# A diffusion backbone step on one core: prompt and sample tokens as two streams after the first mixer

### Which function is being tuned?

```python
def peer(xm, wq, k1, k2, u_tab, v_tab):          # xm: T x 1024
    q = (xt @ wq).reshape(T, 8, 2, 128)
    s1 = jnp.einsum('thd,hnd->thn', q[:, :, 0], k1)
    s2 = jnp.einsum('thd,hnd->thn', q[:, :, 1], k2)
    v1, i1 = lax.top_k(s1, 16)
    v2, i2 = lax.top_k(s2, 16)
    # the 16 best of the 256 sums v1 + v2 give 16 experts eid per token and head, gate = softmax
    ub = jnp.take(u_tab, eb, axis=0)
    act = jax.nn.gelu(jnp.einsum('td,thkd->thk', xb, ub))
    vb = jnp.take(v_tab, eb, axis=0)
    return jnp.einsum('thk,thkd->td', gb * act, vb)

def reference(...):
    for l in range(2):
        # mod_*: 6 vectors per stream from the conditioning vectors c_ctx and c
        op, st = mixer(pre_mod(xp, norm1_g[l], ...), p, zeros)      # RG-LRU, then GLA
        os_, _ = mixer(pre_mod(xs, norm1_g[l], ...), p, cached)     # GLA: sample grid in column order
        xp = xp + mod_p[2] * op
        xs = xs + mod_s[2] * os_
        xp = xp + mod_p[5] * peer(pre_mod(xp, norm2_g[l], ...), *pp)
        xs = xs + mod_s[5] * peer(pre_mod(xs, norm2_g[l], ...), *pp)
    return rmsnorm(xp), rmsnorm(xs), new_state_rglru, new_state_gla
```

### What was edited?

The blocks of both layers become one list of 48: 16 sample blocks and 8 prompt blocks of layer 0, then 16 sample and 8 prompt blocks of layer 1. The GLA mixer, with the norms around it, is written once as a stream and run twice: for the 256 sample tokens during blocks 16 to 21, for the 128 prompt tokens during blocks 24 to 37. Each step of it has a position, a quarter of a block; `| 3` puts all of them at the last quarter, so that about ten steps of the sample stream stand behind the 16 rows of one block. VectorE executes the steps three quarters later in its own order than the other engines. The prompt stream uses PSUM banks 0 and 1, the sample stream 2 to 7. The experts of the eight prompt blocks of layer 0 are picked during its sample blocks. GLA weights go through two slabs and are loaded for each stream, as are the query weights of layer 1. There are 12 buffers for v rows instead of 16; the last block is not split any more, and the first tile's queries no longer go ahead of the others. Memory is laid out anew.

```diff
-US, VS, DS = 8, 16, 8
...
+US, VS, DS = 8, 12, 8
+QUARTERS = [range(4 * q, 4 * q + 4) for q in range(4)]
...
+BLOCKS = []
+for _l in range(DEPTH):
+    BLOCKS += [(_l, _h, _t) for _h in range(PH) for _t in (1, 2)] + [(_l, _h, 0) for _h in range(PH)]
+NBLK = len(BLOCKS)
+SKEW = 3
...
+class Stream:
+
+
+    def __init__(self, tag, w, a, n, rot, rot_end):
+        self.tag, self.w, self.a, self.n = tag, w, a, n
+        self.nt, self.nch = n // P, n // CH
+        self.G = 512 // n
+        self.ng = C // self.G
+        self.steps = 3 if w else 2
...
+        self.stages = [("acc", 0)] + [("t", i) for i in range(self.ng)] + [("n", 0), ("n1", 0), ("n2", 0), ("z", 0)]
+        self.stages += [("l", i) for i in range(self.ng)] + [("q", i) for i in range(self.ng)] + [("ls", 0)]
+        self.stages += [("v", i) for i in heads] + [("cs", 0)] + [("g", i) for i in range(self.ng)] + [("e", 0), ("k3", 0)]
+        self.stages += [("kt", i) for i in range(2 * self.nt)] + [("at", i) for i in range(self.nt)]
+        self.stages += [(step[0], int(step[1])) for step in plan] + [("w", i) for i in range(self.ng)]
+        self.stages += [("n", 1), ("n1", 1), ("n2", 1)] + [("x", i) for i in range(2 * self.nt)]
+        self.final = [("acc", 1)] + [("T", i) for i in range(self.ng)] + [("n", 2), ("y", 0)]
...
+STREAMS = [Stream("P", 0, 0, TP, (0, 1), (0, 1)), Stream("S", 1, TP, TS, (2, 3, 4, 5, 6, 7), (2, 3, 4, 5))]
+PROMPT, SAMPLE = STREAMS
+JOINT = 2
+COST = {"t": 1, "n": 5, "n1": 4, "n2": 4, "z": 5, "l": 2, "q": 7, "ls": 6, "v": 7, "cs": 5, "g": 7, "e": 3, "k3": 6, "kt": 3,
+        "at": 4, "u": 4, "o": 5, "m": 4, "w": 7, "x": 2, "acc": 2, "T": 1, "y": 2}
+
+
+def spread(w, stages, first, end):
+
+    total = sum(COST[s[0]] for s in stages)
+    at, out = 0.0, []
+    for s in stages:
+        out.append((first + int(at / total * (end - first)) | 3, w, s[0], s[1]))
+        at += COST[s[0]]
+    return out
+
+
+_plan = []
+for _h in range(2, PH):
+    _plan += [(4 * (2 * _h - 3), JOINT, "pq", _h), (4 * (2 * _h - 3) + 1, JOINT, "ps", _h)]
+_plan += [(8, 1, "wal", 0)]
+_plan += spread(1, SAMPLE.stages, 64, 86)
+_plan += [(87, 1, "pq", 0), (87, 1, "ps", 0), (88, 1, "pq", 1), (89, 1, "ps", 1)]
+for _h in range(2, PH):
+    _plan += [(4 * (24 + 2 * _h - 3), 1, "pq", _h), (4 * (24 + 2 * _h - 3) + 1, 1, "ps", _h)]
+_plan += [(96, 0, "wal", 0)] + spread(0, PROMPT.stages, 96, 150)
+_plan += [(151, 0, "pq", 0), (151, 0, "ps", 0), (153, 0, "pq", 1), (154, 0, "ps", 1)]
+for _h in range(2, PH):
+    _plan += [(4 * (37 + _h), 0, "pq", _h), (4 * (37 + _h) + 2, 0, "ps", _h)]
+_plan += spread(1, SAMPLE.final, 160, 172)
+_plan += [(4 * NBLK - 1, 0, s, i) for s, i in PROMPT.final]
+STAGES = [[(w, s, i) for p, w, s, i in _plan if p == pos] for pos in range(4 * NBLK)]
+QUERY_AT = {JOINT: 0, 1: PH, 0: 2 * PH}
...
+        LOADS = []
+        for pos in range(4 * NBLK):
+            for w, name, i in STAGES[pos]:
+                if name in ("q", "g", "w"):
+                    per = STREAMS[w].G // 2
+                    base = {"q": 0, "g": 8, "w": 12}[name]
+                    LOADS += [(w, name, i, base + i * per + j) for j in range(per)]
+                elif name == "v":
+                    LOADS += [(w, name, i, 4 + i)]
+                elif name == "pq":
+                    LOADS += [(w, name, i, None)]
+        GLAB = [(w, name, i, m) for w, name, i, m in LOADS if m is not None]
+        GLAB_AT = {(w, m): k for k, (w, name, i, m) in enumerate(GLAB)}
...
+            def mixer_slab(k):
+
+                w, name, i, m = GLAB[k]
+                src, n = (gla_w_out[0], m - 12) if m >= 12 else (gla_w_in[0, :, 0:3 * D], m)
+                if k >= 2:
+                    uw, uname, ui, um = GLAB[k - 2]
+                    sp.wait_ge(sem(STREAMS[uw].tag + "mm"), STREAMS[uw].k[uname, ui] + 1)
+                sp.dma_start(glab[k % 2], src.rearrange("(c p) n -> p c n", p=P)[:, :, n * SW:(n + 1) * SW]
+                             ).then_inc(glab_in[k % 2], 16)
...
+            for w, name, i, m in LOADS:
+                if m is not None:
+                    mixer_slab(slabs_done)
+                    slabs_done += 1
+                    continue
...
+                queries(w, i)
...
@@ gpsimd
...
+            u_rows = peer_u.rearrange("l n d -> (l n) d")
+            v_rows = peer_v.rearrange("l n d -> (l n) d")
+            pool.wait_ge(sem("h_ready"), 32)
+            for g, (layer, h, t) in enumerate(BLOCKS):
+                if t == 0:
+                    pool.wait_ge(sem("idx_p"), PH * layer + h + 1)
+                else:
+                    pool.wait_ge(sem("idx_s"), 2 * PH * layer + 2 * h + t)
+                rows = idx[kept(g)]
+                for j in range(TOPK):
+                    n = g * TOPK + j
+                    if n >= US:
+                        pool.wait_ge(u_free, n - US + 1)
+                    pool.indirect_dma_start(
+                        ubuf[n % US], None, u_rows,
+                        bass.IndirectOffsetOnAxis(ap=rows[:, j:j + 1], axis=0)).then_inc(u_in[n % US], 16)
+                for j in range(TOPK):
+                    n = g * TOPK + j
+                    if n >= VS:
+                        pool.wait_ge(v_free, n - VS + 1)
+                    pool.indirect_dma_start(
+                        vbuf[n % VS], None, v_rows,
+                        bass.IndirectOffsetOnAxis(ap=rows[:, j:j + 1], axis=0)).then_inc(v_in[n % VS], 16)
...
@@ scalar
...
-            modulate_for_peer(0)
-            peer(0)
...
+                elif name == "acc":
+                    g_end = {(1, 0): 16, (0, 0): 24, (1, 1): 40, (0, 1): 48}[w, i]
+                    act.wait_ge(v_free, g_end * TOPK)
+                    for k, b in enumerate(acc_banks[w]):
+                        act.activation(s.xacc[i][:, k * 512:(k + 1) * 512], bank[b], ACT.Copy
+                                       ).then_inc(sem(s.tag + "acc"), 1)
...
+            def stages(pos):
+                for w, name, i in STAGES[pos]:
+                    if name == "pq":
+                        queries(w, i)
+                    elif name == "ps":
+                        scores(w, i)
+                    else:
+                        mixer(w, name, i)
+
+            def rows_of(g, q):
+
+                r = kept(g)
+                if q == 0:
+                    layer, h, t = BLOCKS[g]
+                    if t == 0:
+                        act.wait_ge(sem("idx_p"), PH * layer + h + 1)
+                    else:
+                        act.wait_ge(sem("idx_s"), 2 * PH * layer + 2 * h + t)
+                    act.activation(sc[r][:, :], sc[r][:, :], ACT.Exp, bias=nmax[r][:, 0:1], accum_out=esum[r][:, 0:1]
+                                   ).then_inc(sem("exp_ready"), 1)
+                    act.wait_ge(sem("inner_ready"), g + 1)
+                    act.activation(tanh[g % 2][:, :], inner[g % 2][:, :], ACT.Tanh, scale=GELU_C
+                                   ).then_inc(sem("tanh_ready"), 1)
+                    act.wait_ge(sem("w_ready"), g + 1)
+                for j in QUARTERS[q]:
+                    n = g * TOPK + j
+                    if n >= DS:
+                        act.wait_ge(v_free, n - DS + 1)
+                    act.activation(diag[n % DS][:, :], ident[:, :], ACT.Copy, scale=wts[g % 3][:, j:j + 1]
+                                   ).then_inc(sem("diag_ready"), 1)
...
@@ tensor
...
+            def mixer(w, name, i):
+
+                s = STREAMS[w]
+                if name not in ("wal", "acc", "n1", "n2", "ls", "cs", "e", "k3", "y"):
+                    for key in ([("u", (i, k)) for k in range(2 * s.steps)] if name == "u" else [(name, i)]):
+                        piece(s, name, key)
+
+            def piece(s, name, key):
+
+                mm_sem, ea, ed = sem(s.tag + "mm"), sem(s.tag + "ea"), sem(s.tag + "ed")
+                n, G = s.n, s.G
+                i = key[1]
+                out = bank[s.bank[key]]
+                if s.back[key] is not None:
+                    eng, count = s.back[key]
+                    pe.wait_ge(ea if eng == "A" else ed, count)
+
+                def slab_of(m):
+                    k = GLAB_AT[s.w, m]
+                    pe.wait_ge(glab_in[k % 2], 16 * (k // 2 + 1))
+                    return glab[k % 2]
+
+                def project(base, rhs):
+                    for j in range(G):
+                        if j % 2 == 0:
+                            weights = slab_of(base + i * G // 2 + j // 2)
+                        for c in range(C):
+                            mm = pe.matmul(out[:, j * n:(j + 1) * n], weights[:, c, j % 2 * P:(j % 2 + 1) * P],
+                                           rhs[:, c, :], start=(c == 0), stop=(c == C - 1), skip_group_check=True)
+                    return mm
...
+                elif name == "u":
+                    h, k = i
+                    d, step = divmod(k, s.steps)
+                    chunk = step if d == 0 else s.nch - 1 - step
```

(129 more changed lines are left out.)

1182 lines of the change are left out of this document (525 added, 657 removed).

### What does the profiler show before the change?

One profiled execution on the slowest core, in us unless ns is written; L12 is line 12 of the kernel. 1 busy time (PEld: TensorE's weight loads), 2 busy tenths in 40 slices (PEclk: granted clock), 3 DMA queues, 4 the chain that ended last, 5 costly groups with the idle time before them and its releaser, 6 DMA issues.

```text
span 2945.3 us, 20762 instructions
## 1 busy us (share of the span) xinstructions
PE 2200.1 (75%) x6324; PEld 1063.1 (36%) x6324; DVE 1589.6 (54%) x3961; ACT 497.0 (17%) x1291; POOL 1601.7 (54%) x1543
## 2 busy tenths in 40 slices
PE   6998478767777776485899985877868756885766
PEld 2545233333333333232357652333323322332323
DVE  3253656555756655555433446656574656465544
ACT  2432021111111111111250121111101110111112
POOL 0001767666777676667400017766676767676673
PEclk9999789888898888797999987988879887887888
DMA  9992989889999999889622229999998989898996
GB/s 299 310 315 73 355 332 382 342 307 363 374 371 372 371 377 355 327 338 361 250 74 86 72 73 366 371 365 377 338 367 311 365 317 383 309 367 300 375 371 241
DMA packets 326365, 913.32 MB, mean 310 GB/s; under 512 B 31952, under 2 KB 128464, under 8 KB 325744
## 3 DMA queue, kind: packets, MB, share of 16 engines
q0 software_dynamic: 221184, 805.40, 72.0%
q1 hardware_dynamic: 97840, 101.20, 10.7%
q10 hardware_dynamic: 7232, 5.39, 0.6%
HBM read 909.26 MB, written 2.63 MB: 310 GB/s over the span
## 4 chain that ended last, share of the span: by engine, by line
PE 48%; issue 17%; DVE 10%; POOL 9%; another core or an unknown queue 7%; DMA 7%; ACT 1%; SPq 0%; ACTq 0%; DVEq 0%; POOLq 0%
PE psum L725 30%; PE psum L651 7%; POOL arena L314 6%; DVE arena L1085 4%; DMA arena<-in_peer_u,idx 4%; POOL arena L321 3%; PE psum L689 3%; DMA slab<-in_ada_w 2%; PE psum L616 1%; PE psum L827 1%; PE psum L905 1%; PE psum L766 1%; ACT diag L467 1%; PE psum L638 1%
## 5 line engine op out<-in xcount | busy, mean ns | idle before, releaser
L725 PE MATMUL psum<-arena,diag 128*128 128x512 f32 x3072 | 1463.2, 637 | 591.0 <-issue 337.6
L314 POOL DMA_INDIRECT arena<-in_peer_u,idx x768 | 836.3, 1089 | 930.4 <-issue 533.9
L1085 DVE SCALAR_TENSOR_TENSOR arena<-arena,xtok 128x1024 f32<-128x1024 f32 x768 | 931.1, 1225 | 501.5 <-DMA arena<-in_peer_u,idx 366.0
L725 PEld LDWEIGHTS psum<-arena,diag 128*128 128x128 f32 x3072 | 617.8, 205 | 1425.1 <-issue 1424.8
L321 POOL DMA_INDIRECT arena<-in_peer_v,idx x768 | 761.4, 991 | 379.0 <-issue 205.1
L467 ACT ACTIVATE diag<-ident,wts 128x128 f32<-128x128 f32 x768 | 259.7, 393 | 978.3 <-PE psum L725 393.4
L689 PE MATMUL psum<-area 128*128 128x384 f32 (+1 forms) x512 | 192.2, 523 | 78.4 <-issue 70.1
L651 PE MATMUL psum<-arena,slab 128*128 128x384 f32 x672 | 227.2, 497 | 7.1 <-DVE arena L1154 4.9
L689 PEld LDWEIGHTS psum<-area 128*128 128x128 f32 x512 | 106.0, 209 | 165.9 <-issue 108.9
L651 PEld LDWEIGHTS psum<-arena,slab 128*128 128x128 f32 x672 | 129.4, 194 | 99.4 <-issue 13.0
L1105 DVE SCALAR_TENSOR_TENSOR wts<-tanh,ex 128x16 f32<-128x16 f32 (+2 forms) x52 | 9.2, 178 | 193.1 <-issue 177.2
(11 more groups left out here) (218 smaller groups left out, 1326.2 us busy)
## 6 DMA issues: line engine op xcount, KB each, us to landing
slab<-in_ada_w SPq DMA_DIRECT2D x33, 1024.0 KB
area<-in_peer_wq SPq DMA_DIRECT2D x16, 1024.0 KB
arena<-in_peer_u,idx POOLq DMA_INDIRECT x768
arena<-in_peer_v,idx POOLq DMA_INDIRECT x768
slab<-in_gla_w_in SPq DMA_DIRECT2D x12, 1024.0 KB
keys<-in_ada_w SPq DMA_DIRECT2D x8, 1024.0 KB, 9.1
area<-in_ada_w SPq DMA_DIRECT2D x7, 1024.0 KB, 7.8
slab<-in_rg_w_in SPq DMA_DIRECT2D x5, 1024.0 KB
```

Of the source, the lines that this page charges most:

```text
L314: pool.indirect_dma_start(ubuf[n % US], None, u_rows, bass.IndirectOffsetOnAxis(ap=rows[:, j:j + 1], axis=0)).then_inc(u_in[n % US], 16)
L725: mm = pe.matmul(acc[t][:, half * 512:(half + 1) * 512], diag[j % DS][:, :], vbuf[n % VS][:, half * 512:(half + 1) * 512], start=False, st ...
L1085: dve.scalar_tensor_tensor(ubuf[n % US], ubuf[n % US], 1.0, xtok[:, t * D:(t + 1) * D], ALU.mult, ALU.mult, accum_out=dots[t][:, j:j + 1]) ...
```

### What were the times without the change?

| | before |
|---|---|
| time, median of 3 | 2967.71 us |
| profiled execution, its own time | 2947.12 us |
| its span in the profile | 2945.3 us |
| TensorE busy (matmul) | 2200.1 us, 75% |
| VectorE busy | 1589.6 us, 54% |
| ScalarE busy | 497.0 us, 17% |
| GpSimd busy | 1601.7 us, 54% |
| DMA | 913.32 MB, mean 310 GB/s |
| mean granted TensorE clock | 0.863 |

### What happened to the run time?

New time over old: 1.0621, so slower.

The changed kernel took 3155.30 us (median of 10 runs, 3124.26 to 3172.12) against 2966.64 us for the kernel before (10 runs, 2944.56 to 2991.40): ratio 1.0621, 95% interval 1.0574 to 1.0669. It is 6% slower. The profiled execution has a span of 3116.5 us, mean granted clock 0.846 (before: 2945.3 us and 0.863).

A forecast was written before the change was run, and what follows sets the result against it. Outside the mixer the gathers were taken to set the pace. From 2945 us, minus 330 for the GLA stage, plus 120 sample lumps, 50 prompt lumps, 30 weight loads and 20 start and end: 2835 us, range 2740 to 2925.

The forecast's parts named there:

- The stage with the idle DMA engines: GLA stage, 1430 to 1760 us, DMA engines 20 to 32% busy: its 330 us go as a stage of their own.
- TensorE's work in the six sample lumps: Sample part of the GLA work in blocks 16 to 21: 195 us of TensorE time, about 33 us a block.
- The 24 more weight slabs: GLA and second-layer query weights loaded once per stream: 25 MB, 68 us at 368 GB/s, perhaps 30 us showing.
- hand-overs in a sample lump "add some 4 us": Blocks 16 to 21: TensorE to ScalarE to VectorE hand-overs add 4 us to 16 us of overrun, 120 us in six.
- a slack of 17 us: In an ordinary 48 us block, value matmuls hold TensorE for 30.5 us, leaving 17 us.
- the prompt lumps "fill the slack": Prompt GLA work, 11 us in each of 14 blocks, just about fills TensorE's slack: 50 us added.
- the plainer start and the undivided last block: Start of layer 0 and the last block, both made simpler: 20 us added.
- Twelve value buffers: With only 12, none comes free during a lump, and each wait inside it stops the gathers.
- The strongest way to the other side: Lumps chained across three in-order engines: sample 60 us, prompt 20 us, ordinary blocks losing 1 us; about 2980 us, no gain.

### Why was the prediction wrong?

The forecast was 2835 us with a range of 2740 to 2925; the changed kernel took 3155.3 us, 6.2% more than the kernel before (2966.6).

**Main cause.** Work was put in front of the next block's weights on VectorE and ScalarE, the two engines that make them. Each of these engines works in the order of its program, and TensorE cannot begin a block before the 16 weights of each token exist. At the end of a block, VectorE and ScalarE entered the mixer's steps (about ten behind each other, a lump) before they finished the next block's dot products, softmax and tanh; in the first 16 blocks VectorE chose the experts of a prompt block between the eighth and ninth dot product. TensorE's work did not grow (2188.5 us against 2200.1), but its idle time did, from 745 to 928 us, and 566 us of it were waits for diagonal matrices, which ScalarE makes from the weights (253 in the kernel before; part of the rise took the place of idle time before the same matmuls for which no cause shows, the two together rose from 591 to 723 us). With nothing changed but that order in the lump blocks (softmax, tanh and weights ahead of the lump) the kernel took 3016.1 us, 139 less; 88 us of that are seen in the blocks whose order changed, the rest in blocks with the same code. With only the choice of experts moved behind the weights it took 3069.3 us, 86 less, and blocks 0 to 16 fell from 846 to 777 us (763 in the kernel before). With both, 3006.3 us: 27 us over the kernel before on its chip, where the changed kernel is 189 us over. The Trainium skill, "PSUM — Partial Sum Buffer", section "Engine vs sequencer instructions", says of the queues of ScalarE, VectorE and GpSimd that they "are strict FIFO"; the trace agrees, VectorE sat 33.73 us in a lump with four dot products of the next block still to do behind it.

These two orders account for the slowdown against the kernel before, but not for the distance to the forecast: 3006 us is still 171 us above 2835. The rest lies mostly in the lumps, in the terms below.

**What was right.** The stage with the idle DMA engines did go: the stretch from block 22 to block 24 fell from 401 to 101 us, 300 us where the forecast took off 330. TensorE's work in the six sample lumps had been put at 195 us and was 208 us (the sum over the six stretches between value rows, with the first queries of the next layer). The 24 more weight slabs had been put at 25 MB and 30 us: 25.3 MB more were moved, and TensorE's waits for slabs of the mixer add up to 7 us in the sample lumps and 18 in the prompt lumps.

**The step that failed first: hand-overs in a sample lump "add some 4 us".** The six sample blocks were forecast at 48 us each plus 20: 16 by which TensorE's work overran a slack of 17 us, and 4 for hand-overs between engines, so 68 us. They took 85.1 us (510.5 in all). TensorE worked 386 of these us, 64 a block, as forecast, and stood 124 us, 21 a block in place of 4: 48 us in front of value matmuls, 37 of them for diagonal matrices, and 76 us in front of the matmuls of the steps. The price of 4 us rested on no row; at most it echoed the GLA stage of the kernel before, where TensorE was 97 to 99% busy in the middle. Why it held there and not here was not tested; the difference to be seen is that the lump now shares VectorE and ScalarE with the blocks around it. The kernel before had already stood 108 us in its same six blocks, and the forecast meant to fill that. When the steps were spread over four positions a block instead of one, TensorE's work unchanged, the kernel took 3006.6 us, 149 less, and TensorE's idle time before the matmuls of the steps, over both streams, fell from 154 to 62 us, while that before value matmuls rose from 241 to 253. The order with the weights first did the opposite: 136 us before value matmuls, 188 before those of the steps. So the two edits remove different waits, and neither reaches the forecast; the two together were not run.

**The same step again: the prompt lumps "fill the slack", 50 us.** They cost 179 us: 14 blocks took 61.1 us each. TensorE was busy 41.7 us a block, so its slack would have held the work. The slack was real: in the kernel before, 544 us more TensorE work, tied to no other engine, cost 108 us. What the sum left out is that a mixer step is not TensorE work alone. Its reading and scaling by ScalarE and VectorE stand in the way of the weights, and of the 271 us that TensorE stood in this stretch 193 were spent before value matmuls, 158 of them for diagonal matrices.

**A term that was missing.** Blocks 0 to 15, which hold no mixer steps, became 83 us longer. The forecast saw that the experts of eight more blocks are chosen there, but not where in VectorE's order; the diff showed it. A term of 20 us for the plainer start and the undivided last block was not needed: the start took as long as before (324.9 us against 325.7) and the end 8 us less.

**A mechanism that was not borne out.** Twelve value buffers were counted as a danger, and GpSimd's 739 us of waiting for them looks like its proof. The kernel before with 12 buffers was 1.1% faster by the ratio than with 16 (2912.1 us against 2958.3) though GpSimd waited there too, and gathering the next block's u rows ahead of the last v rows brought the changed kernel nothing (3144.7 us). That makes the wait a consequence in all likelihood; the changed kernel with 16 buffers, which would settle it, was not run.

**The strongest way to the other side**, slow lumps in a chain across three in-order engines, named the right mechanism with sample lumps of 60 us; from the last value row of one block to the first of the next the six took 53 us on average (320 us in all). Its sum of about 2980 us (its own terms add up to some 2990) was still short, because it took prompt lumps at 20 us and ordinary blocks at 1 us more.

**What stays open.** With both changes of order, blocks 16 to 22 still take 506 us and blocks 24 to 38 816 us, where 48 us a block would give 288 and 672. Part of the first is TensorE's work itself (380 us in six blocks). TensorE is idle for 127 and 235 us there, 106 and 109 of them before matmuls of the steps, of which waits for weight slabs are 12 and 11 us. How much of the rest the hand-overs within the steps cost, and how much the gathers, was not tested by a run. Nor is it known why single unchanged stretches differ by 20 to 40 us from one kernel's profile to another's.

### What carries over to other kernels?

When work is moved under a loop that has idle engines, list for every engine what stands behind it in program order; slack of one engine can be filled only by work that delays nothing on the engines that feed it, so put the loop's next critical product (here the weights) first and the guest behind it. Price a guest step as its whole chain, not by its share of the busiest engine. And do not take the longest wait of a profile as the cause: GpSimd's 739 us of waiting for buffers pointed at the buffers and at the gather order, and neither brought anything when changed, while the 219 us for diagonal matrices in the lump blocks led to the order that mattered. Compare idle time as a whole as well: when one wait shrinks, another can take its place.

### What did the runs show of the hardware?

Twelve buffers for value rows gave a faster kernel than sixteen: 2912.07 against 2958.27 us, ratio 0.9894 (0.9849 to 0.9940), and nearly all its blocks took 42 to 55 us, where those of the kernel before swung between about 32 and 68. The cause was not looked for.

The final stage of a choice of experts (from the candidate sums to the index, VectorE alone) took 5.7 us in most blocks, but up to 22.6 us in the kernel before and 17.4 us in the changed one, with 4 to 5 us between single small instructions, as in the rows from 980 to 1006 us above; every case of 10.5 us or more had at least seven gathers of GpSimd beside it. That alone proves little, since a longer stage has room for more of them, and gathers are not enough: in the kernel before, 28 of the 48 choices had five gathers beside them, as many as fit at one each 1.24 us, and took 5.7 to 6.4 us. What holds VectorE in the others the profile does not say. The Trainium skill, "GPSIMD Engine Reference", section "Specifications", has the SBUF interfaces of GpSimd shared with VectorE, with contention for VectorE instructions in a two-port mode or with two SBUF inputs; no run here tells whether that is it.
